# Modulation sums on TensorE, sums of squares and the low part of h on VectorE, in a hybrid decoder layer

**Profiler page.** How to read it: one execution, slowest core, us unless ns; L and a number is a source line. 1 busy time by engine, 2 the same in 40 slices (tenths; PEclk the granted TensorE clock), 3 DMA queues, 4 the chain that set the end, 5 groups by cost and what they waited for, 6 DMA issues and landing times.

```text
span 746.4 us, 8413 instructions; the slowest of 8 cores (737.7 to 746.4 us)
## 1 busy us (share of the span) xinstructions
PE 671.3 (90%) x3142; PEld 542.9 (73%) x3142; DVE 566.7 (76%) x620; ACT 357.9 (48%) x428; POOL 370.6 (50%) x161
## 2 busy tenths in 40 slices
PE   4848999999799998999899877987999987989996
PEld 0547977888678876788778655856889866778775
DVE  0599676864969997898789998778665486996885
ACT  3433454453342426232313754675555755657673
POOL 0065611238563657167113942546434464787683
PEclk9878999999899999999999998999999996878787
DMA  8943402023452344223601955665344995799850
GB/s 253 342 162 121 162 21 94 28 86 116 141 166 85 113 141 155 100 84 114 198 0 54 302 191 202 206 226 201 113 169 141 276 339 177 258 294 294 280 168 28
DMA packets 32448, 123.19 MB, mean 165 GB/s; under 512 B 3604, under 2 KB 3860, under 8 KB 31000
## 3 DMA queue, kind: packets, MB, share of 16 engines
q1 hardware_dynamic: 31976, 122.08, 50.3%
q10 hardware_dynamic: 432, 0.58, 0.3%
HBM read 122.12 MB, written 0.52 MB: 164 GB/s over the span
## 4 chain that ended last, share of the span: by engine, by line
PE 59%; DVE 23%; issue 5%; DMA 5%; ACT 4%; POOL 2%; SPq 1%; DVEq 0%; ACTq 0%; POOLq 0%
PE ps L677 56%; DMA ada<-ada 3%; DVE ada_acc L1302 2%; DVE part_lo L575 2%; DVE top L1365 2%; DVE conv L1404 2%; DMA ring<-w_units 2%; DVE score L1367 2%; DVE xdt L1482 2%; ACT part_hi L1079 1%; DVE xs_own L1484 1%; DVE low_extra L575 1%; PE ps L863 1%; DVE conv L1402 1%; DVE conv L1406 1%
## 5 line engine op out<-in xcount | busy, mean ns | idle before, releaser
L1079 ACT CAST part_hi<-ring 128x1024 fp32r<-128x1024 f32 x136 | 140.7, 1048 | 56.6 <-PE ps L677 52.1
L575 POOL TENSOR_TENSOR low_extra<-ring,part_hi 128x1024 fp32r<-128x1024 f32 x35 | 94.1, 2689 | 131.6 <-ACT part_hi L1079 131.2
L677 PE MATMUL ps<-h_hi,xw_hi 128*128 128x512 f32 (+1 forms) x352 | 136.1, 387 | 0.6 <-DVE dt L1360 0.4
L677 PE MATMUL ps<-h_lo,xw_hi 128*128 128x512 f32 (+1 forms) x352 | 133.5, 379 | 0.0
L575 POOL TENSOR_TENSOR part_lo<-ring,part_hi 128x1024 fp32r<-128x1024 f32 x35 | 101.1, 2890 | 26.7 <-ACT part_hi L1079 25.4
L677 PE MATMUL ps<-h_hi,xw_lo 128*128 128x512 f32 (+1 forms) x352 | 107.5, 379 | 0.0
L602 POOL TENSOR_TENSOR xw_lo<-xw_raw,xw_hi 128x1024 fp32r<-128x1024 f32 x24 | 59.1, 2465 | 96.3 <-ACT xw_hi L1063 96.3
L613 POOL TENSOR_TENSOR ada_sum<-ada_sum,ada_in_t 128x1024 f32<-128x1024 f32 x28 | 70.3, 2511 | 56.7 <-ACT ada_in_t L1069 55.1
L575 DVE TENSOR_TENSOR part_lo<-ring,part_hi 128x1024 fp32r<-128x1024 f32 x33 | 77.2, 2340 | 24.0 <-ACT part_hi L1079 24.0
L677 PEld LDWEIGHTS ps<-h_hi,xw_hi 128*128 128x128 f32 x352 | 66.4, 189 | 12.8 <-issue 0.7
L677 PEld LDWEIGHTS ps<-h_hi,xw_lo 128*128 128x128 f32 x352 | 66.2, 188 | 12.8
(11 more groups left out here) (292 smaller groups left out, 1480.5 us busy)
## 6 DMA issues: line engine op xcount, KB each, us to landing
ring<-w_units SPq DMA_DIRECT2D x140, 512.0 KB, 5.9
ada_in_t<-ada_rest SPq DMA_DIRECT2D x32, 512.0 KB, 3.9
xw_raw<-w_conv SPq DMA_DIRECT2D x24, 512.0 KB, 5.0
ada<-ada SPq DMA_DIRECT2D x8, 1024.0 KB, 10.8
x_t<-xt SPq DMA_DIRECT2D x8, 512.0 KB, 12.0
small_raw<-w_small SPq DMA_DIRECT2D x1, 1440.0 KB, 26.7
w_uk_sb<-w_uk_t SPq DMA_DIRECT2D x1, 1024.0 KB, 9.8
w_uv_sb<-w_uv_r SPq DMA_DIRECT2D x1, 1024.0 KB, 8.3
```

The costliest lines, as they stand in the source:

```text
L575: engine.tensor_tensor(part_lo[s][:, :, :], ring_of(n)[:, :, :], part_hi[s][:, :, :].bitcast(F32), ALU.subtract).then_inc(unit_low[low_sid ...
L677: return nc.tensor.matmul(o, a, b, start=start, stop=stop)
L1079: nc.scalar.copy(part_hi[n % PARTS][:, :, :], ring_of(n)[:, :, :]).then_inc(unit_rounded, 1)
```

**Old kernel.**

| | before |
|---|---|
| median of 3 runs | 749.99 us (748.99 to 751.74) |
| span of the profiled execution, slowest core | 746.4 us |
| spans of the eight cores | 737.7 to 746.4 us |
| TensorE busy | 671.3 us (90%) |
| VectorE busy | 566.7 us (76%) |
| ScalarE busy | 357.9 us (48%) |
| GpSimd busy | 370.6 us (50%) |
| chain that ended last, TensorE's share | 59% |

**Task.**

```python
c_act = jax.nn.silu(c)
mod = (c_act @ ada_w[layer] + ada_b[layer])[:, None, :]
sh_m, sc_m, gt_m, sh_f, sc_f, gt_f = jnp.split(mod, N_MOD, axis=-1)
h = rms_norm(x, norm_g[layer, 0]) * (1 + sc_m) + sh_m     # x: (1, 1024, 1024)
...
proj = h @ w_in
```

**Change tried.** TensorE now multiplies the modulation blocks themselves by `c_act`: 16 matmuls with one moving column for each block, in place of VectorE's sums and four matmuls. All eight blocks have a place of their own, so their loads wait for nothing, and `small_raw` is loaded after the first of them. The squares are added up on VectorE in `sq_sum`, and eight matmuls with one column of ones sum it over features, directly into a column per token tile. VectorE makes every `h_lo`, and the second half of `small_lo`; GpSimd keeps the first half and the masking of tile ends. ScalarE no longer writes the shifted x back. TensorE runs one modulation block fewer ahead of the loop over k (`k + 2` in place of `k + 3`), and the eighth token tile joins at block 6 in place of block 4. Declarations of semaphores and of two tiles are cut from the diff.

```diff
@@ -321,9 +319,10 @@
     xw_raw = [place(f"xw_raw{s}", [P, KT, P]) for s in range(2)]
     xw_hi = [place(f"xw_hi{s}", [P, KT, P], F32R) for s in range(2)]
     xw_lo = [place(f"xw_lo{s}", [P, KT, P], F32R) for s in range(2)]
-    ada0 = [place(f"ada0_{s}", [P, KT, 2 * P], F32, C_AT + 8 * K * s) for s in range(3)]
     LOW_AT = at[0]
     low_extra = [place(f"low_extra{s}", [P, UK, 512], F32R) for s in range(2)]
+    ada0 = [place(f"ada0_{k}", [P, KT, 2 * P], F32, where) for k, where in enumerate(
+        (C_AT, H_AT + 16 * K, H_AT + 48 * K, H_AT + 24 * K, H_AT + 56 * K, C_AT + 8 * K, C_AT + 16 * K, LOW_AT))]
     part_hi = [place(f"part_hi{s}", [P, UK, 512], F32R, C_AT + 4 * K * s) for s in range(PARTS)]
     part_lo = low_extra + [place(f"part_lo{s}", [P, UK, 512], F32R, C_AT + (8 + 4 * s) * K) for s in range(2, PARTS)]
 
...
@@ -516,15 +516,14 @@
             for k in range(KT):
                 sp.dma_start(x_t[:, k, :], d_xt[k]).then_inc(xt_in[k], 16)
             for k in range(KT):
-                if k == 3:
+                if k == 1:
                     sp.dma_start(small_raw[:, :, :], d_small).then_inc(small_in, 16)
-                if k >= 3:
-                    sp.wait_ge(ada0_summed, k - 2)
-                sp.dma_start(ada0[k % 3][:, :, :], d_ada0[k]).then_inc(ada0_in[k % 3], 16)
-            sp.wait_ge(ada0_summed, 7)
+                sp.dma_start(ada0[k][:, :, :], d_ada0[k]).then_inc(ada0_in[k], 16)
+            sp.wait_ge(mod_step, 1)
             load_xw(0)
             load_xw(1)
-            sp.wait_ge(small_split, 2)
+            sp.wait_ge(small_split, 1)
+            sp.wait_ge(small_split_by_dve, 1)
             for n in range(FIRST_SPLIT):
                 load_unit(n)
             sp.wait_ge(xn_ready, KT)
...
@@ -587,13 +586,6 @@
 
         @block.gpsimd
         def _(pool):
-            def small_low(j):
-
-                pool.wait_ge(small_rounded, j + 1)
-                c = slice(j * KT // 2, (j + 1) * KT // 2)
-                nc.gpsimd.tensor_tensor(small_lo[:, c, :], small_raw[:, c, :], small_hi[:, c, :].bitcast(F32),
-                                        ALU.subtract).then_inc(small_split, 1)
-
             def xw_low(u):
                 pool.wait_ge(xw_rounded, u + 1)
                 if u >= 2:
...
@@ -612,7 +604,9 @@
                 else:
                     nc.gpsimd.tensor_tensor(ada_sum[b][:, :], ada_sum[b][:, :], ada_in_t[i % 2][:, :], ALU.add).then_inc(ada_added, 1)
 
-            small_low(0)
+            pool.wait_ge(small_rounded, 1)
+            nc.gpsimd.tensor_tensor(small_lo[:, 0:KT // 2, :], small_raw[:, 0:KT // 2, :], small_hi[:, 0:KT // 2, :].bitcast(F32),
+                                    ALU.subtract).then_inc(small_split, 1)
 
             def seg_low(g):
 
...
@@ -630,19 +624,11 @@
             pool.wait_ge(vec_in, 16)
             valid = vec[:, V_VALID:V_VALID + NT - 1].rearrange("p (t o) -> p t o", o=1).broadcast_to([P, NT - 1, TAPS - 1])
             for k in range(KT):
-                pool.wait_ge(h_rounded, k + 1)
-                if k in H_LOW_BY_DVE:
-                    pool.wait_ge(h_low_by_dve, H_LOW_BY_DVE.index(k) + 1)
-                    pool.sem_inc(h_low, 1)
-                else:
-                    nc.gpsimd.tensor_tensor(h_lo[:, k, :], x_t[:, k, :], h_hi[:, k, :].bitcast(F32), ALU.subtract).then_inc(h_low, 1)
-                pool.wait_ge(h_low, 2 * k + 1)
+                pool.wait_ge(h_low_by_dve, k + 1)
                 for part in (h_hi, h_lo):
                     ends = part[:, k, 0:OWN0].rearrange("p (t s) -> p t s", s=P)[:, :, P - TAPS + 1:P]
                     nc.gpsimd.tensor_tensor(ends, ends.bitcast(F32), valid, ALU.mult).then_inc(h_low if part is h_hi else h_split, 1)
-                pool.wait_ge(h_low, 2 * k + 2)
-                if k == 0:
-                    small_low(1)
+                pool.wait_ge(h_low, k + 1)
             xw_low(0)
             xw_low(1)
 
...
@@ -712,29 +698,24 @@
 
             def mod_columns(k):
 
-                pe.wait_ge(ada0_summed, k + 1)
+                pe.wait_ge(ada0_in[k], 16)
                 if k:
                     pe.wait_ge(mod_read, k)
                 for part in range(2):
-                    for a in range(2):
-                        ins = mm(ps[:, 3, part:1 + part], ada0_acc[k % 2][:, a, part * P:(part + 1) * P], ones[:, 0:1],
-                                 start=(a == 0), stop=(a == 1))
+                    c = 2 * k + part
+                    for kk in range(KT):
+                        ins = mm(ps[:, 3, c:c + 1], ada0[k][:, kk, part * P:(part + 1) * P], c_act[:, kk:kk + 1],
+                                 start=(kk == 0), stop=(kk == KT - 1))
                 ins.then_inc(mod_step, 1)
 
 
             pe.wait_ge(consts_in, 16)
-            for k in range(KT):
-                pe.wait_ge(sq_ready, k + 1)
-                for q in range(2):
-                    ins = mm(ps[0:1, q, :], ones[:, 0:1], x_sq[k % 2][:, q * 512:q * 512 + 512], start=(k == 0), stop=(k == KT - 1))
-                ins.then_inc(sums_step, 1)
+            pe.wait_ge(sq_added, KT - 1)
+            for t in range(NT):
+                ins = mm(ps[:, 2, t:t + 1], sq_sum[:, t * P:(t + 1) * P], ones[:, 0:1], start=True, stop=True)
+            ins.then_inc(sums_turned, 1)
+            pe.wait_ge(c_ready, 1)
             mod_columns(0)
-
-            pe.wait_ge(sums_copied, 1)
-            for t in range(NT):
-                ins = mm(ps[:, 2, t:t + 1], rms[0:1, t * P:(t + 1) * P], ones[0:1, 0:1], start=True, stop=True)
-            ins.then_inc(sums_turned, 1)
-            mod_columns(1)
 
             pe.wait_ge(rstd_ready, 1)
             for t in range(NT):
...
@@ -753,13 +734,13 @@
                     ins.then_inc(small_done, 1)
 
 
-            mod_columns(2)
+            mod_columns(1)
             pe.wait_ge(rms_ready, 1)
             for k in range(KT):
-                if k + 3 < KT:
-                    mod_columns(k + 3)
+                if k + 2 < KT:
+                    mod_columns(k + 2)
                 pe.wait_ge(h_split, k + 1)
-                pe.wait_ge(small_split, 1 if k < KT // 2 else 2)
+                pe.wait_ge(small_split if k < KT // 2 else small_split_by_dve, 1)
                 if k < KT - 2:
                     for t in range(EARLY):
                         small(k, t)
...
@@ -769,9 +750,9 @@
                         small(k - 1, t)
                         small(k, t)
 
-                if k == KT - 4:
+                if k == KT - 2:
                     pe.wait_ge(mod_read, KT)
-                for m in range(k + 1) if k == KT - 4 else [k] if k > KT - 4 else []:
+                for m in range(k + 1) if k == KT - 2 else [k] if k > KT - 2 else []:
                     for t in range(EARLY, NT):
                         small(m, t)
 
...
@@ -1039,10 +1020,8 @@
             for k in range(KT):
                 act.wait_ge(xt_in[k], 16)
                 if k >= 2:
-                    act.wait_ge(sums_step, k - 1)
+                    act.wait_ge(sq_added, max(k - 2, 1))
                 nc.scalar.activation(x_sq[k % 2][:, :], x_t[:, k, :], ACT.Square).then_inc(sq_ready, 1)
-            act.wait_ge(sums_step, KT)
-            nc.scalar.copy(rms[0:1, :], two(0)[0:1, :]).then_inc(sums_copied, 1)
             act.wait_ge(var_ready, 1)
             nc.scalar.activation(stat[:, S_V:S_V + NT], stat[:, S_V:S_V + NT], ACT.Sqrt).then_inc(root_ready, 1)
 
...
@@ -1059,7 +1038,7 @@
                 if u >= 2:
                     act.wait_ge(x_done, u - 1)
                 else:
-                    act.wait_ge(ada0_summed, KT)
+                    act.wait_ge(mod_step, KT)
                 nc.scalar.copy(xw_hi[u % 2][:, :, :], xw_raw[u % 2][:, :, :]).then_inc(xw_rounded, 1)
 
             def ada_scale(i):
...
@@ -1081,10 +1060,7 @@
 
             for k in range(KT):
                 act.wait_ge(xn_ready, k + 1)
-                ins = nc.scalar.activation(h_hi[:, k, :], x_t[:, k, :], ACT.Identity, bias=mod0[:, 2 * k:2 * k + 1])
-                if k not in H_LOW_BY_DVE:
-                    ins = nc.scalar.activation(x_t[:, k, :], x_t[:, k, :], ACT.Identity, bias=mod0[:, 2 * k:2 * k + 1])
-                ins.then_inc(h_rounded, 1)
+                nc.scalar.activation(h_hi[:, k, :], x_t[:, k, :], ACT.Identity, bias=mod0[:, 2 * k:2 * k + 1]).then_inc(h_rounded, 1)
             xw_high(0)
             xw_high(1)
 
...
@@ -1289,57 +1265,40 @@
             def all_tiles(r, n=NT):
                 return r.rearrange("p (o h) -> p o h", o=1).broadcast_to([P, n, NS])
 
-            def ada0_block(k):
-
-                dve.wait_ge(ada0_in[k % 3], 16 * (k // 3 + 1))
-                if k >= 2:
-                    dve.wait_ge(mod_step, k - 1)
-                first = V.n
-                for kk in range(KT):
-                    o, t = ada0_acc[k % 2][:, kk % 2, :], ada0[k % 3][:, kk, :]
-                    if kk >= 2:
```

(53 more changed lines are left out.)

**After the run.** New time over old: 1.0231, so slower.

The kernel with the change takes 767.69 us (median of 4 runs, 765.38 to 768.18) against 750.87 us before (median of 4 runs): a ratio of 1.0231, 95% interval 1.0190 to 1.0272. It is slower by about 17 us.

The account below looks back on a forecast made before the run. TensorE was taken to bound the stage before the large units: 45.7 us through block 1, six rounds to 103 us, 66 more matmuls to 113 us, 24 us later, 22 kept. Forecast 772 us, range 757 to 787 us.

Parts of the forecast that it names:

- the cost that the prediction named: Modulation blocks on TensorE: 32 one-column records instead of 8 each, eight blocks costing 34 to 59 us between the small matmuls.
- the low clock: TensorE before the large units: clock probably low for long, matmuls and transposes at half rate from 31 us on.
- 5.3 us for 21 small matmuls at the half clock: Small projection, each round: 21 small matmuls take 3.4 us at 0.163 us each, or 5.3 at 0.25 us.
- A round of a block and 21 small matmuls: TensorE after block 1: six rounds of about 9.5 us each, from 45.7 us to 103 us.
- The cost of a block: One modulation block's 32 records on TensorE: 4.2 us at the full clock, 7.4 us at the half clock.
- its rival, a block of 2 us that TensorE hides: Modulation blocks: overlapping weight loads, small projection ends near 76 us, 737 us in all; faster by over 0.5% given 0.06.
- the small projection's end, 88.94 us before: Before the large units: base for the delay; an end at 113 us is 24 us later, of which 22 kept.
- with the full clock throughout ... still 3 us later: Small projection of the changed kernel: the same sum at the full clock ends near 92 us, 3 us later than before.
- A shift passes to the end: From 94.75 us TensorE runs the large units almost without a gap, so a shifted small projection end reaches the kernel's end.
- The squares' early end: Statistics at the start: the squares' matmuls go, statistics start earlier, with the sums there at 23.4 us.

**Why the prediction was right, and the steps that were not.**

**The direction and the size.** 772 us was forecast (757 to 787), and slower by over 0.5% with a chance of 0.89; 767.69 us was measured, against 750.87 us before. The direction came from the cost that the prediction named. That the size came so near is in part luck, as two of its readings of the kernel before were wrong, one making the loss too large and one too small (below), and the cores themselves end the stage 12.7 us apart.

**The main cause is TensorE's clock under one-column matmuls.** With the change TensorE is busy but for 0.3 us from 23 us to the first large unit, and from 60 to 110 us it is granted 0.67 of its clock on the slowest core, a mix of its two levels (2.4 and 1.2 GHz). The run that only widened the moving operand from 1 to 128 columns kept the number of matmuls and their time at the same clock (32 records: 6.97 and 6.69 us at the half clock), was granted 1.00 in the same stretch, reached the first large unit 17.8 us earlier on the mean core (91.5 against 109.3 us), and took 743.48 us. The prediction named the low clock, but it had no row that told the reason: the stretch that it went by, 40 to 50 us before at 0.53, is one in which TensorE was busy for 4.22 us of 10, and after the change the clock is low with TensorE busy throughout. It expected the low clock in the blocks themselves "for long", and the durations bear that out for the first three (6.97, 6.83 and 6.96 us). Later blocks ran mostly at the full clock, 4.2 to 4.5 us, and the small matmuls behind each of them paid: 5.9 us (70.65 to 76.51) for 21 where the full clock takes 3.4.

The Trainium skill (TensorE: Matmul & The Clock Gate, section HAM oscillation — how this bites in real kernels) tells of TensorE falling back to half rate in every round of a loop because it waits between bursts. Here the rate swings in the same way in every round, and TensorE does not wait: 10.00 us busy of every 10. A busy share is no proof of a kept clock; the measurement decides.

**A price that was too low: 5.3 us for 21 small matmuls at the half clock.** It was read from a stretch of the kernel before that ran at both levels:

```profile
70.85 0.33 PE L677 MATMUL ps<-small_lo,h_hi 128*128 128x360 f32 x1
71.02 0.33 PE L677 MATMUL ps<-small_hi,h_lo 128*128 128x360 f32 x1
...
73.50 0.50 PE L677 MATMUL ps<-small_hi,h_lo 128*128 128x360 f32 x1
73.80 0.50 PE L677 MATMUL ps<-small_hi,h_hi 128*128 128x360 f32 x1
```

The starts lie 0.17 us apart, then 0.30, so the 0.25 us for one was a mean of the two. A round of a block and 21 small matmuls, forecast at about 9.5 us, came out at 10.15 us on the slowest core.

**The cost of a block.** The prediction took four times the time of 8 records of the kernel before, 4.2 to 7.4 us; measured 4.2 to 7.0. With that its rival, a block of 2 us that TensorE hides, falls. That the moving operand does not set this time is shown by the widened run; the weight loads, busy for 6.56 us under 6.69 us of 128-column matmuls, are the likely limit, which no run tried by itself. The Trainium skill (TensorE: Matmul & The Clock Gate, section Back-to-back issue gap) says that the spacing of matmuls is set by both the weight load and the matmul. Here the matmul's part does not show: 128 columns in place of one did not lengthen the block.

**The step that failed: "the small projection's end, 88.94 us before", from which the delay was counted.** That is the point at which the chain of waits left TensorE, for ScalarE's statistics. TensorE went on with small matmuls until 94.4 us, as the timeline of the kernel before shows:

```profile
94.03 0.33 PE L677 MATMUL ps<-small_hi,h_lo 128*128 128x360 f32 x1
...
94.75 0.47 PE L677 MATMUL ps<-h_hi,xw_hi 128*128 128x512 f32 x1 [0.40 <-DVE dt L1360]
```

The end after the change was forecast at 113 us; the large units start between 105.5 and 118.2 us, 109.3 us on the mean core. Taken from 94 us, the same 113 us is 19 us later and not 24. So the base made the loss 5 us too large, while on the slowest core the sum was 5 us too short (118.2 us).

**What followed from it: "with the full clock throughout ... still 3 us later".** This sum, for the changed kernel at the full clock, ended near 92 us, and against 94 us that is earlier and not later. With 128 columns, where the clock is full from the second block on, the large units start at 91.5 us on the mean core, 2.6 us earlier than before the change (94.1). So at the full clock the modulation matmuls are no loss against the kernel before, in which TensorE waited for VectorE; the half clock is the loss. They are not free: with seven eighths of them left out, the large units start at 74.7 us. And against the sums on VectorE with the rest of the change kept, the widened matmuls reach the first large unit 1.6 us later (91.5 against 89.9 us on the mean core). The medians point the same way (743.48 and 741.74 us), but the intervals of the two ratios overlap (0.9908 to 1.0005 and 0.9866 to 0.9937), so that difference is not settled.

**"A shift passes to the end"** held: 15.3 us on the mean core at the first large unit, 14.0 us in the mean span, 16.8 us in the medians.

**The other parts.** With the sums back on VectorE and the rest of the change kept, the kernel took 741.74 us (ratio to before 0.9902, 0.9866 to 0.9937): the rest gains about 1%. The squares' early end gained nothing in the changed kernel itself, since block 0 came first on TensorE: `rms` was copied at 36.70 us against 36.57.

**What to carry to other kernels.**

Before moving a vector product to TensorE, ask what clock it will leave behind: many weight loads with one moving column kept the engine busy here, and on the slowest core about two thirds of the time at half rate (0.67 granted), and the matmuls behind them paid. If the moving operand does not set the time, a wider one can be free and keep the clock, as it was here. And when a chain of waits leaves an engine, that is not the engine's end: read the end of a stage from the last instruction of its kind.

**What was not expected of the hardware.**

128 moving columns cost no more than one in a stream of fp32 weight loads (6.69 against 6.97 us for 32 records at the half clock), and made the kernel 21 us (by the ratios) to 24 us (by the medians) faster.

The eight cores run the same program, and with one-column blocks they drifted apart: in the profiled execution the first large unit starts at 105.5 us on the first of them and 118.2 us on the last, as these lines of core 6 and core 4 (instructions that read the tile `xw_hi`; first and last start) show:

```profile
L663 PE MATMUL ps<-h_hi,xw_hi x352: 224/389/534, 105.5 to 412.7; 128*128 128x512 f32 x160, 128*128 128x132 f32 x16
```

```profile
L663 PE MATMUL ps<-h_hi,xw_hi x352: 224/389/774, 118.2 to 425.2; 128*128 128x512 f32 x160, 128*128 128x132 f32 x16
```

With 128 columns they lie within 2.6 us (90.0 to 92.6). The later cores show the longer half-clock stretches: from 60 to 100 us the three that start their large units last (118.2, 113.8 and 111.9 us) were granted 0.67, 0.71 and 0.71, the other five 0.78 or 0.79. The core that was latest also had the longest span, 763.6 us. What makes the clock stay low for longer on one core than on another was not tried.
